# Hybrid decoder step on one core: where the last expert's output and the last two norms are summed

### What does this kernel compute?

```python
def rms_norm(x, g):
    y = x * lax.rsqrt(jnp.mean(x * x, axis=-1, keepdims=True) + EPS) * g
...
        x = x + f                                              # f: the experts' output
        gate = jax.nn.sigmoid(rms_norm(x, norm_ple_g[i]) @ w_ple_gate[i])
        x = x + gate * (p[i] @ w_ple[i])
    return rms_norm(x, norm_final_g), ...
```

### What does the change do?

1. `LAST_BANK` becomes (5, 6, 2, 3, 4, 0, 1, 7): the eight scatter tiles have eight different banks, and the wait for `moe_done` goes. `PG_BANK` and `FIN_BANK` are renumbered to fit.
2. `sums(5)` stops after tile 5. `stat(5)` becomes `stat_late`, three fp32 matmuls of 264 columns that accumulate: GpSimd's sum, the square of tile 6 and the square of tile 7.
3. `sums(6)`, `sum_done` and VectorE's L1232 go. TensorE sums the squares of each tile itself: `sum_squares(k)`, three matmuls of one column after each `final(k)`, all accumulating in bank 4, with one matmul ahead of them that writes zeros there.
4. The scaled copy and the square of tile 7 move from ScalarE to VectorE.

```diff
-        FIN_BANK = ((3, 4), (5, 6), (7, 0))
-        LAST_BANK = (5, 6, 2, 3, 4, 5, 6, 2)
-        PG_BANK = (0, 1, 2, 4, 5, 6, 1, 2)
+        FIN_BANK = ((3, 0), (6, 1), (2, 7))
+        FIN_STAT = 4
+        LAST_BANK = (5, 6, 2, 3, 4, 0, 1, 7)
+        PG_BANK = (5, 6, 2, 4, 0, 1, 7, 5)
...
-                tiles = 6 if norm == 6 else KT
+                tiles = 6 if norm == 5 else KT
...
             sums(5)
-            sums(6)
...
                 final_tile(6)
-                final_tile(7)
                 return
...
                 add(7)
-                dve.wait_ge(sq_ready, 7)
-                dve.wait_ge(sqr_done, SQR[6] + 7)
-                v.tensor_tensor(nwt[:, :], sacc[:, :], sq_tile(6, 6), ALU.add).then_inc(sum_done, 1)
+                v.tensor_scalar(xg_tile(7), x[:, 7, :], vec[:, GAIN[6] + 7:GAIN[6] + 8], None,
+                                ALU.mult).then_inc(last_done, 1)
+                v.tensor_tensor(sq_tile(6, 7), x[:, 7, :], x[:, 7, :], ALU.mult).then_inc(last_done, 1)
...
                     out = PS[:, LAST_BANK[j], 0:T]
-                    if j >= 5:
-                        pe.wait_ge(moe_done, j - 4)
...
-                    stat(5)
+                    stat_late()
...
-                    if j >= 6:
-                        pe.wait_ge(tile_taken, t + j - 4)
+                    if j == 7:
+                        pe.wait_ge(tile_taken, t + 1)
...
+            def stat_late():
+                pe.wait_ge(sq_ready, 6)
+                pe.wait_ge(sqr_done, SQR[5] + 8)
+                pe.wait_ge(ms_ready, turn_of(5))
+                for n, part in enumerate((sacc, sq_tile(5, 6), sq_tile(5, 7))):
+                    ins = mm(PS[:, 3, 0:T], ones, part[:, :], start=n == 0, stop=n == 2)
+                ins.then_inc(stat_ready, 1)
...
-                pe.wait_ge(xg_done, k + 1)
+                if k < 7:
+                    pe.wait_ge(xg_done, k + 1)
+                else:
+                    pe.wait_ge(last_done, 1)
...
+            def sum_squares(k):
+                if k == 0:
+                    pe.wait_ge(tile_taken, TB[1]["pg"] + 4)
+                    mm(PS[:, FIN_STAT, 0:3], con[0:64, C_ID:C_ID + 128], con[0:64, C_ID + 64:C_ID + 67],
+                       start=True, stop=False, skip_group_check=True)
+                if k < 7:
+                    pe.wait_ge(sqr_done, SQR[6] + k + 1)
+                else:
+                    pe.wait_ge(last_done, 2)
+                for i, at in enumerate(FIN_AT):
+                    ins = mm(PS[:, FIN_STAT, i:i + 1], sq_tile(6, k)[:, at:at + 128], ones[:, 0:1],
+                             start=False, stop=k == 7, skip_group_check=True)
+                return ins
...
             for k in range(7):
                 final(k)
+                sum_squares(k)
             final(7).then_inc(finT_ready, 1)
-            pe.wait_ge(sum_done, 1)
-            pe.wait_ge(sqr_done, SQR[6] + 8)
-            pe.wait_ge(tile_taken, TB[1]["pg"] + 7)
-            for i, at in enumerate(FIN_AT):
-                for n, part in enumerate((nwt, sq_tile(6, 7))):
-                    ins = mm(PS[:, 1, i:i + 1], part[:, at:at + 128], ones[:, 0:1], start=n == 0, stop=n == 1)
+            ins = sum_squares(7)
             ins.then_inc(stat_ready, 1)
```

More of the change, by code:

```diff
@@ L367, in program @@
         eps_done, pprod = sem("eps_done"), sem("pprod")
-        in_x2, warm_ready, sum_done = sem("in_x2"), sem("warm_ready"), sem("sum_done")
+        in_x2, warm_ready, last_done = sem("in_x2"), sem("warm_ready"), sem("last_done")
         sqr_done, xg_done = sem("sqr_done"), sem("xg_done")
@@ L1134, in _ @@
             act.wait_ge(stat_ready, 6)
-            nc.scalar.activation(frs[:, 0, :], PS[:, 1, 0:3], ACT.Sqrt, bias=epsb[:, :],
+            nc.scalar.activation(frs[:, 0, :], PS[:, FIN_STAT, 0:3], ACT.Sqrt, bias=epsb[:, :],
                                  scale=1.0 / D).then_inc(root_ready, 1)
@@ L1750, in _ @@
             dve.wait_ge(root_ready, 6)
-            link(v.tensor_scalar(frs[:, 2, :], PS[:, 1, 0:3], 1.0 / D, EPS, ALU.mult, ALU.add))
+            link(v.tensor_scalar(frs[:, 2, :], PS[:, FIN_STAT, 0:3], 1.0 / D, EPS, ALU.mult, ALU.add))
             link(v.reciprocal(frs[:, 1, :], frs[:, 0, :]))
@@ L1777, in ple_pe, with moe_pe @@
                       each=(x_split({0: 16, 1: 40}[l]) if i == 0 else None))
-        def moe_pe(pe, ready, three, tiles_hi, tile_lo, stat):
+        def moe_pe(pe, ready, three, tiles_hi, tile_lo, stat_late):
             mm = nc.tensor.matmul
@@ L2406, in _ @@
                 else:
-                    moe_pe(pe, ready, three, tiles_hi, tile_lo, stat)
+                    moe_pe(pe, ready, three, tiles_hi, tile_lo, stat_late)
             pe.wait_ge(ms_ready, 5)
@@ L2413, in final @@
                 if k in (0, 4):
-                    pe.wait_ge(tile_taken, TB[1]["pg"] + (6 if k else 5))
-                pe.wait_ge(xg_done, k + 1)
+                    pe.wait_ge(tile_taken, TB[1]["pg"] + (7 if k else 3))
+                if k < 7:
+                    pe.wait_ge(xg_done, k + 1)
+                else:
+                    pe.wait_ge(last_done, 1)
                 for i, at in enumerate(FIN_AT):
```

### What does the profiler show before the change?

One profiled execution on the slowest core, in us unless ns is written; L12 is line 12 of the kernel. 1 busy time (PEld: TensorE's weight loads), 2 busy tenths in 40 slices (PEclk: granted clock), 3 DMA queues, 4 the chain that ended last, 5 costly groups with the idle time before them and its releaser, 6 DMA issues.

```text
span 1731.2 us, 27364 instructions
## 1 busy us (share of the span) xinstructions
PE 1708.1 (99%) x10378; PEld 1520.0 (88%) x10378; DVE 1397.9 (81%) x1268; ACT 1084.4 (63%) x921; POOL 193.8 (11%) x170
## 2 busy tenths in 40 slices
PE   8999999999999999999999999999999999999997
PEld 7999999999999999888888888888888888888787
DVE  6786776556597867798888888888888888888898
ACT  4345444344563454677777777777777777777766
POOL 3112310000221122430000000000000000000002
PEclk9999999999999999999999999999999999999999
DMA  9655555655556554599999999999999999999990
GB/s 307 222 181 168 171 172 172 192 191 150 195 184 197 179 178 155 176 359 389 369 392 389 356 388 370 364 394 366 377 381 369 377 384 343 395 385 348 383 341 26
DMA packets 281520, 494.92 MB, mean 286 GB/s; under 512 B 8456, under 2 KB 127448, under 8 KB 281444
## 3 DMA queue, kind: packets, MB, share of 16 engines
q1 hardware_dynamic: 275088, 473.03, 76.9%
q0 software_dynamic: 6144, 20.67, 4.5%
q10 hardware_dynamic: 212, 0.14, 0.0%
HBM read 481.58 MB, written 12.23 MB: 285 GB/s over the span
## 4 chain that ended last, share of the span: by engine, by line
PE 88%; DVE 7%; ACT 2%; DMA 1%; issue 1%; POOL 1%; DVEq 0%; ACTq 0%; POOLq 0%; SPq 0%
PE PS L1894 11%; PE PS L1898 11%; PE PS L1897 11%; PE PS L2111 10%; PE PS L2114 10%; PE PS L2115 10%; PE PS L1914 6%; PE PS L1917 6%; PE PS L1918 6%; DVE wlo L1524 3%; ACT whi L988 2%; PE PS L1932 1%; DMA raw<-in_w_exp_gu 1%; PE PS L2348 1%; POOL sacc L599 0%
## 5 line engine op out<-in xcount | busy, mean ns | idle before, releaser
L1524 DVE TENSOR_TENSOR wlo<-raw,whi 128x2048 fp32r<-128x2048 f32 x450 | 1041.1, 2318 | 228.6 <-ACT whi L988 223.6
L988 ACT ACTIVATE whi<-raw 128x2048 fp32r<-128x2048 f32 x450 | 862.0, 1918 | 372.4 <-PE PS L2111 169.3
L1894 PE MATMUL PS<-whi,xh 128*128 128x512 f32 x896 | 354.9, 396 | 3.2 <-DVE wlo L1524 2.5
L1898 PE MATMUL PS<-whi,xl 128*128 128x512 f32 x896 | 349.6, 390 | 0.0
L1897 PE MATMUL PS<-wlo,xh 128*128 128x512 f32 x896 | 348.5, 389 | 0.0
L2111 PE MATMUL PS<-xh,whi 128*128 128x264 f32 x1168 | 334.1, 286 | 1.4 <-DVE z L1555 1.0
L2114 PE MATMUL PS<-xl,whi 128*128 128x264 f32 x1168 | 331.0, 283 | 0.0
L2115 PE MATMUL PS<-xh,wlo 128*128 128x264 f32 x1168 | 330.8, 283 | 0.0
L2111 PEld LDWEIGHTS PS<-xh,whi 128*128 128x128 f32 x1168 | 220.1, 188 | 2.7 <-DVE xl L1531 0.8
L2114 PEld LDWEIGHTS PS<-xl,whi 128*128 128x128 f32 x1168 | 220.2, 189 | 0.2
L2115 PEld LDWEIGHTS PS<-xh,wlo 128*128 128x128 f32 x1168 | 219.0, 188 | 0.0
(11 more groups left out here) (314 smaller groups left out, 1680.5 us busy)
## 6 DMA issues: line engine op xcount, KB each, us to landing
raw<-in_w_exp_gu SPq DMA_DIRECT2D x224, 1024.0 KB, 7.1
raw<-in_w_exp_down SPq DMA_DIRECT2D x112, 1024.0 KB, 6.6
raw<-in_w_in SPq DMA_DIRECT2D x44, 1024.0 KB, 5.8
raw<-in_w_dense_gu SPq DMA_DIRECT2D x28, 1024.0 KB, 5.1
raw<-in_w_dense_down SPq DMA_DIRECT2D x16, 896.0 KB, 5.1
raw<-in_w_o SPq DMA_DIRECT2D x8, 1024.0 KB, 5.0
raw<-in_w_ple_gate SPq DMA_DIRECT2D x8, 1024.0 KB, 7.1
scr<-in_state_ret POOLq DMA_DIRECT2D x8, 512.0 KB, 4.7
```

The lines of the kernel that those rows point to most:

```text
L988: nc.scalar.activation(whi[:, c % CAST, :], raw[:, c % RAW, :], ACT.Copy).then_inc(hi_done, 1)
L1524: v.tensor_tensor(wlo[:, c % CAST, :], raw[:, c % RAW, :], whi[:, c % CAST, :].bitcast(F32), ALU.subtract).then_inc(lo_done, 1)
L1894: ins = mm(PS[:, bank, :], gh[:, 128 * kk:128 * kk + 128], wh, start=kk == 0, stop=False)
L1898: ins = mm(PS[:, bank, :], gl[:, 128 * kk:128 * kk + 128], wh, start=False, stop=kk == 7)
```

### How long did it take before?

| | us |
|---|---|
| median of three runs | 1734.99 |
| lowest and highest of them | 1733.37, 1735.57 |
| the profiled execution's own time | 1732.99 |
| its span | 1731.2 |
| TensorE busy | 1708.1 (99%) |
| VectorE busy | 1397.9 (81%) |
| ScalarE busy | 1084.4 (63%) |
| GpSimd busy | 193.8 (11%) |

### Faster or slower?

The kernel needs nearly the same time, 0.26% more.

| | before | after |
|---|---|---|
| median of fifteen runs each, side by side | 1732.75 | 1736.69 |
| lowest and highest of them | 1729.58, 1736.27 | 1732.94, 1741.52 |
| the profiled execution's own time | 1732.99 | 1734.48 |
| its span | 1731.2 | 1732.7 |

The ratio is 1.0026, with a 95% interval from 1.0017 to 1.0034: the changed kernel is slower by about 4.5 us (2.9 to 5.9). The forecast difference was +1.97 us, within 0.2%; rival B stood at +4.4. That the time forecast (1737.0) and the time measured (1736.69) lie so close is partly luck: the three runs of before on which the forecast stood gave 1734.99, fifteen gave 1732.75, and the difference was forecast too small by about as much.

The account below looks back on a forecast made before the run. TensorE, busy 99% of the span, was taken to bound the kernel, with the old tail waiting on VectorE's x7. Terms 0, +0.21 and +1.76 gave +1.97 us on 1734.99, so 1736.96; range 1735.2 to 1740.9.

Parts of the forecast that it names:

- rival B: Final tail on TensorE: the clock falls to half inside it, +4.4 us, 1739.4; chance 0.36.
- Part 1: Eight scatter banks: the gate chunk starts about 0.6 us sooner but gives it back waiting for VectorE's splits; worth 0.
- Part 2: Second last norm's sum: three late sums put TensorE 0.21 us later; VectorE's reciprocal moves from 1703.50 to about 1702.95.
- Part 3, the gain on offer: Final tail: VectorE finishes x7 1.2 us sooner, but this is worth nothing because TensorE is last.
- Part 3, 74 passes at about 0.11: Final tail: transposes, sums and zeroing take 8.17 us of TensorE at the full clock; ScalarE's root starts 1.97 us later.
- Rival C: Final tail: one-column passes cost only 0.03 us in a long run, -2.0 us, 1733.0; chance 0.08.
- The clock: Final tail: the forecast, chance 0.50, priced all passes at the full clock because the new tail has no gaps.
- The 25 ns floor: Small matmuls start about 25 ns apart; by it 50 passes cost 1.25 us and the change gains 2.3 us.

Follow-up runs that it names:

- e_tail_only: The changed kernel with norm 5's sum put back to seven GpSimd adds and one matmul; 1736.27 against 1732.06 before, 1.0028.
- e_late: The kernel before plus eight scatter banks and norm 5's five adds with three late sums, final norm unchanged; 1732.19 against 1732.06, 1.0000.
- e_single: The changed kernel with the final norm's squares in fp32r, one pass a sum, 50 passes instead of 74; 1730.52 against 1733.03 before, 0.9986.
- e_wide: The changed kernel with square sums and zeroing matmul widened, 128 columns a sum instead of one; 1.0011 and 1.0024 against before.
- e_two_sums: The changed kernel without the square sums of tiles 1 to 6, 38 passes instead of 74; 1731.61 against 1733.03 before, 0.9982.
- e_shared: The changed kernel with GpSimd adding final-norm squares of tiles 0 to 5, TensorE summing three parts at the end; 0.9999 against before.
- e_mixed: e_single with GpSimd adding tiles 0 to 4, TensorE summing that in fp32 and tiles 5 to 7 in one pass each; 1731.52 against 1731.97 before, 0.9993.
- e_banks: The kernel before with only the eight scatter banks and no waits for the adds; 1731.14 against 1732.06, 1.0004.

### Why was the prediction right or wrong?

**Part 1, put at 0: right.** The wait went, the gate's first matmul began 0.60 sooner (0.6 forecast, from 1692.66, which is the load of its weights; the matmul follows at 1692.78), and the lead was given back to VectorE's splits, from k=3 on and not only at k=6 and k=7. The tail start moved by 0.02.

**Part 2, put at +0.21 for TensorE, -0.55 for the reciprocal: right.** Measured: tail start 26.00 to 26.18 (mean of three), +0.18; reciprocal -0.54 to -0.58; the two casts 4.48 where two of 2.28 had been forecast, less their overlap. The Trainium skill (SBUF — State Buffer, section SBUF: two separate sides) says that an operation of VectorE with two SBUF inputs and one of GpSimd that reads SBUF exclude each other from a shared pair of ports for the whole instruction. The casts agree: 5.59 or 5.60 beside GpSimd's last adds (before, e_tail_only), the last of which takes 2.67 in place of 0.83, and 4.48 without them (e_late, after).

**Part 3, the gain on offer (x7 1.2 us sooner) and that it is hidden: right.** x7 came 1.2 us sooner (29.83 to 28.64), and VectorE then waited 7.0 us for the root.

**Part 3, 74 passes at about 0.11: right for the full clock.** A round of nine passes takes 0.95, which is 0.106 each. Rival C needed 0.03 and is out; a one-column pass is no cheaper in a run of 74 than in one of ten. The Trainium skill (TensorE: Matmul & The Clock Gate, section LDWEIGHTS) puts the load of the weights at their columns over 1.2, which is 107 ns for 128; the 0.106 of this tail and the 0.107 of e_single agree. At the lower clock it is not the price: a round of 1.81 us is 0.20 a pass. The 25 ns floor, named beside rival C, is not seen in any of these tails.

**The clock: wrong, and this is the failed step.** I put the forecast at the full clock with "The new tail has no gaps, which speaks for the full clock", and gave the fall (rival B) 0.36. The gaps were the wrong suspect. Four tails of these passes lost the clock, and in each TensorE was busy without a gap ahead of the fall (6.20, 4.90 and 3.20 us in the three profiles of after, 6.30 in e_tail_only); two with as many passes and 128 columns in each sum kept it. The row that I leaned on, the dense stretch at the start of the kernel at 1.00, holds 19 transposes of which 12 move 128 columns, one 56 and six 8; here 24 of 74 passes do. So it was nearer to e_wide than to this tail. The sentence that "two of three of its passes move one column, which speaks against" was the one to follow. Had the forecast been B, it would have been +4.4 (23 x 0.10 is 2.3 and not 2.4, so +4.3), with the fall 5.6 us into the tail. Measured: 4.9 us into it on the mean of the three profiles of after (3.27, 5.10, 6.26), 31 passes left on the mean (45, 29, 18) at 0.09, hence 2.8 us more; +4.9 by the traces, +4.5 by the timed runs.

The transposes are not what lost it either. The Trainium skill (same page, Part 4: PE-mode transpose) says that the full clock doesn't engage for them. e_wide, with 24 transposes among its 74 passes, held 1.00 over 9.2 us; that tail holds fp32 matmuls too, so it doesn't test the rule by itself, but the transposes did not cost it the clock.

**The range** reached into B and so took in the measured time. The middle of it came out by luck: the base was 2.2 us too high, the difference 2.5 us too small. The chances followed the same wrong choice: 0.65 for within 0.2%, 0.33 for slower, where the ratio is 1.0026.

**What stays open.** When in the tail the clock falls differs from one execution to the next (3.3 to 6.4 us in), and no run shows what sets the moment; The tails of e_single, e_two_sums, e_shared, e_mixed, e_late and e_banks kept 1.00 to their ends, but these come 4.5 to 6.3 us in, no later than some of the falls; so they don't show whether a longer tail of their mix would keep it. e_wide widens the sums and the zeroing matmul together, and no run has a width between one column and 128 in them but the two columns of e_single. And the timed runs put e_single 2.5 us under before, where the trace of this stretch finds 0.6.

### What carries over to other kernels?

At the end of a kernel, count TensorE's passes and not its arithmetic: an fp32 sum that moves one column is two passes of 0.11 us, as long as two transposes of 128 x 128, so a reduction moved there from idle engines has to be paid in passes, and the one-pass format halves it. When a term of the sum needs the full clock, look for a row with the same width of moving operand and not only one that is as dense; a tail that was 100% busy, but moved one column in two of three passes, lost it in each of its four profiles here. And a gain on an engine is to be priced at what is late next: 1.2 us of VectorE were real in every profile and worth nothing, as TensorE was last.

### What did the runs show of the hardware that I had not expected?

TensorE at 100% busy went from a granted clock of 1.00 (2.4 GHz) to 0.50 (1.2 GHz) in the middle of a tail in which two of three passes move one column, in four of four profiles (3.27, 5.10, 6.26 and 6.44 us after the tail started), and a round of nine passes from 0.95 to 1.81 us. Moving 128 columns in each pass of the sums, which is 128 times their work, cost 0.05 us a round and kept the clock in two of two profiles, so that the tail took 9.22 us in place of 9.92 to 12.63: the fuller matmul was the faster one.
